# Expert gathers woven earlier, and in steps of two rows, into the sample mixers of a two-layer trunk

**Profiler page.** How to read it: one execution, slowest core, us unless ns; L and a number is a source line. 1 busy time by engine, 2 the same in 40 slices (tenths; PEclk the granted TensorE clock), 3 DMA queues, 4 the chain that set the end, 5 groups by cost and what they waited for, 6 DMA issues and landing times.

```text
span 3408.0 us, 27773 instructions
## 1 busy us (share of the span) xinstructions
PE 1982.8 (58%) x10194; PEld 1172.5 (34%) x10194; DVE 1769.4 (52%) x3951; ACT 360.0 (11%) x801; POOL 1720.4 (50%) x1540
## 2 busy tenths in 40 slices
PE   6876566666894340246878766666893000047787
PEld 4655455553561230241233155553570000001111
DVE  2421568884129788992001468884138788840000
ACT  2221021111110100000010011111210000000000
POOL 0000046443333677886655656443433777766665
PEclk7877677776897565578999987787896555579999
DMA  6554479555776899889999988555775899999998
GB/s 228 175 179 172 173 260 345 165 173 197 251 270 245 294 388 345 302 302 349 358 347 365 341 302 325 173 161 195 269 280 181 285 368 373 357 368 360 356 361 319
DMA packets 249063, 959.26 MB, mean 281 GB/s; under 512 B 32352, under 2 KB 33504, under 8 KB 231136
## 3 DMA queue, kind: packets, MB, share of 16 engines
q0 software_dynamic: 221184, 805.40, 65.2%
q1 hardware_dynamic: 19584, 142.62, 11.4%
q10 hardware_dynamic: 8160, 9.46, 0.8%
HBM read 955.01 MB, written 2.36 MB: 281 GB/s over the span
## 4 chain that ended last, share of the span: by engine, by line
PE 24%; POOL 23%; DVE 21%; DMA 16%; issue 12%; ACT 2%; ACTq 0%; another core or an unknown queue 0%; POOLq 0%; DVEq 0%
POOL sb_ring L467 23%; PE pb L488 16%; DMA sb_ring<-in_peer_v,sb_idxT 9%; PE pv L488 7%; DVE sb_ring L1782 6%; DMA sb_ring<-in_peer_u,sb_idxu 4%; PE pb L491 1%; DVE sb_pos L1694 1%; ACT sb_big L968 1%; DMA sb_wring<-in_w_q_blocks 1%; DVE sb_big L1481 1%; DVE sb_big L1689 1%; ACT sb_hT L968 1%; DVE sb_big L1353 1%; DVE sb_big L1500 1%
## 5 line engine op out<-in xcount | busy, mean ns | idle before, releaser
L467 POOL DMA_INDIRECT sb_ring<-in_peer_u,sb_idxu x768 | 977.3, 1272 | 947.8 <-DVE sb_gatew L1754 429.3
L467 POOL DMA_INDIRECT sb_ring<-in_peer_v,sb_idxT x768 | 742.9, 967 | 720.2 <-PE pv L488 464.3
L1782 DVE CUSTOM_DVE_ANT_0 sb_ring<-sb_ring,sb_h 128x1024 f32<-128x1024 f32 x768 | 916.4, 1223 | 152.0 <-DMA sb_ring<-in_peer_u,sb_idxu 114.3
L488 PE MATMUL pv<-sb_ring,sb_wcol 128*32 128x512 f32 x3072 | 750.9, 651 | 179.2 <-DMA sb_ring<-in_peer_v,sb_idxT 139.5
L488 PE MATMUL pb<-sb_hT,sb_wring 128*128 128x256 f32 (+1 forms) x2304 | 450.9, 360 | 159.1 <-ACT sb_cinP L968 63.2
L488 PEld LDWEIGHTS pb<-sb_hT,sb_wring 128*128 128x128 f32 x2304 | 393.6, 217 | 235.5 <-issue 72.8
L488 PEld LDWEIGHTS pv<-sb_ring,sb_wcol 128*32 128x32 f32 x3072 | 134.8, 114 | 733.9 <-DMA sb_ring<-in_peer_v,sb_idxT 488.9
L488 PE MATMUL pb<-sb_big 128*128 128x128 f32 (+2 forms) x1888 | 263.6, 313 | 112.1 <-DVE sb_big L1481 79.1
L488 PEld LDWEIGHTS pb<-sb_big 128*128 128x128 f32 (+1 forms) x1888 | 256.8, 223 | 124.1 <-DVE sb_big L1481 84.1
L491 PE MATMUL pb<-sb_cst,sb_dots 128*128 128x128 f32 x6 | 2.6, 426 | 404.4 <-DVE sb_dots L1788 400.4
L1795 DVE COPY sb_accv<-pv 128x1024 f32<-128x1024 f32 x6 | 7.3, 1225 | 386.7 <-PE pv L488 377.2
(11 more groups left out here) (213 smaller groups left out, 1684.7 us busy)
## 6 DMA issues: line engine op xcount, KB each, us to landing
sb_wring<-in_w_mod_blocks SPq DMA_DIRECT2D x48, 1024.0 KB
sb_wring<-in_w_in_blocks SPq DMA_DIRECT2D x40, 1024.0 KB
sb_wring<-in_w_q_blocks SPq DMA_DIRECT2D x32, 1024.0 KB
sb_wring<-in_w_out_blocks SPq DMA_DIRECT2D x16, 1024.0 KB
sb_ring<-in_peer_u,sb_idxu POOLq DMA_INDIRECT x768
sb_ring<-in_peer_v,sb_idxT POOLq DMA_INDIRECT x768
sb_keysT<-in_keysT ACTq DMA_DIRECT2D x2, 1024.0 KB
sb_cst<-in_cst ACTq DMA_DIRECT2D x1, 1545.0 KB, 11.1
```

What stands on the lines that cost most here:

```text
L467: pool.indirect_dma_start(ring[:, j, :], None, a["tab_" + kind][l_of(q)], bass.IndirectOffsetOnAxis(ap=of, axis=0)).then_inc(rows_in[j], 16)
L488: return nc.tensor.matmul(out, lhsT, rhs, start=start, stop=stop)
L1782: dve.tensor_tensor_reduce(out=ring[:, j, :], in0=ring[:, j, :], in1=h2[:, t, :], scale=1.0, scalar=0.0, op0=ALU.mult, op1=ALU.add, accum_ ...
```

**Old kernel.**

| what | value |
| --- | --- |
| time, median of 3 runs | 3406.99 us (3393.53 to 3419.72) |
| profiled execution, its time | 3409.84 us |
| its span | 3408.0 us |
| TensorE matmuls busy | 1982.8 us (58%) |
| VectorE busy | 1769.4 us (52%) |
| GpSimd busy | 1720.4 us (50%) |
| HBM traffic, mean | 281 GB/s, 959.26 MB |
| gathers from the u table | 768, 1272 ns of GpSimd each |
| gathers from the v table | 768, 967 ns of GpSimd each |

**Computes.**

```python
def block(args):
    xb, ib, gb = args
    act = jax.nn.gelu(jnp.einsum('ted,td->te', jnp.take(u_tab, ib, axis=0), xb).astype(f32),
                      approximate=False)
    w = (gb * act).astype(x.dtype)
    return jnp.einsum('te,ted->td', w, jnp.take(v_tab, ib, axis=0))
...
y = jnp.concatenate([y_ssd, y_gdn, y_fn, y_att], axis=-1) @ p['w_out']
x = x + g1 * y
h2 = rmsnorm(x, p['norm2_w']) * (1.0 + sc2) + sh2
x = x + g2 * peer(h2, p['peer_w_q'], p['peer_keys'], p['peer_u'], p['peer_v'])
```

**Modification.** Three constants of the weave change. A u step was four rows (half a ring) and is now two; a v step stays at four. Costs are counted in half rings, so that a u step counts 0.5. The target that the passed weight is compared with is now scaled by `AHEAD`: in the prompt mixers all of the weight, in the sample mixers 0.78 of it, so that there all woven work is due when 78 per cent of the weight has passed. In the weights of a sample mixer (476 in all) the u rows were due by 238 and are due by 186; the v rows were due by 476 and are due by 371. The stages' weights in order: norm1 8, proj 99, scal 12, pre 8, intra0 53, intra1 53, scan 45, fnet 5, attp 9, att0 15, att1 15, out 34, query 72, topk0 24, topk1 24.

```diff
 HB = 4
 STEP = 2 * HB
+UB = 2
+AHEAD = (1, 0.78)
 STEPS = SLOTS // STEP
...
-                own += [("u", q, t, i, i + 1, (h,)) for i in range(STEPS) for h in range(2)]
+                own += [("u", q, t, i, i + 1, (h,)) for i in range(STEPS) for h in range(STEP // UB)]
...
-        total, steps, past, n = sum(w for _, w in pts), sum(it[0] in ("u", "v", "modblocks") for it in own), 0, 0
+        cost = {"u": UB / HB, "v": 1, "modblocks": 1}
+        total, steps, past, n = AHEAD[UNITS[u][0]] * sum(w for _, w in pts), sum(cost.get(it[0], 0) for it in own), 0, 0
         for k, w in pts:
             past += w
-            ran = sum(it[0] in ("u", "v", "modblocks") for it in own[:n])
-            while n < len(own) and (own[n][0] not in ("u", "v", "modblocks") or ran + 1 <= past / total * steps + 1e-6):
+            ran = sum(cost.get(it[0], 0) for it in own[:n])
+            while n < len(own) and (own[n][0] not in cost or ran + cost[own[n][0]] <= min(1, past / total) * steps + 1e-6):
                 if own[n][0] in ("gelu", "end", "modsum") and not isinstance(k, str):
                     break
-                ran += own[n][0] in ("u", "v", "modblocks")
+                ran += cost.get(own[n][0], 0)
                 n += 1
...
-        main.append(("u", q, t, 0, STEPS, (0, 1)))
+        main.append(("u", q, t, 0, STEPS, range(STEP // UB)))
...
-                        for j in range(h * HB, h * HB + HB):
+                        for j in range(h * UB, h * UB + UB):
```

**Effect.** Change in run time: +0.99%.

The changed kernel takes 3438.66 us (median of 10 runs, 3426.62 to 3458.24) against 3405.69 us of the kernel before on the same chips: a ratio of 1.0099, 95% interval 1.0074 to 1.0124. It is about 33 us slower, outside the forecast range of 3345 to 3430 us. The profiled execution has a span of 3442.8 us.

What follows compares the result with a forecast made beforehand. Sample mixers were taken as bound by their serial TensorE, VectorE and ScalarE chain, layer 1's prompt mixer by gathers. About -3 us per sample mixer and -8 in the prompt mixer, with some hiding about -19, gave 3388 us, 3345 to 3430.

Steps and rivals of the forecast that it cites:

- About 8 v half-steps: Second chunk stage, per sample mixer: these come and some 7 of 8 u half-steps go, forecast at -10 us.
- nearly 5 more between scan and output projection: Scan to output projection, per sample mixer: nearly 5 v half-steps more in the chain, forecast at +13 us.
- 16 more gathers in the projection: Projection, per sample mixer: 16 gathers of 0.52 MB more, spare transfer room for most of it, forecast at +6 us.
- Two more u half-steps in the first chunk stage (intra0): First chunk stage, per sample mixer: it gets 2 u half-steps more, forecast at +9 us.
- Seven to eight v half-steps less in the query stage: Query stage, per sample mixer: about 7.7 v half-steps of 1.85 us each leave the chain, forecast at -14 us.
- no last v step and sum at the mixer's close: End of each sample mixer: the last v half-step and the tile's sum no longer close it, forecast at -7 us.
- Steps of two even out the ring in the prompt mixer: Prompt mixer of layer 1: steps of two rows free the ring more evenly, a third of 22 us, forecast at -8.
- The strongest way to the other side: Projection transfer-bound, chunk and scan v steps fully in chain, no prompt mixer gain: about 3440 us; slower by over 1%: 0.16.

**Why the prediction was wrong.**

The forecast was 3388 us, a little faster; the kernel takes 3438.66 us, 33 us more than before.

The main cause, shown by a run: the v rows of the sample mixers drawn forward, which TensorE takes out of the ring of gathered rows. A kernel with the changed kernel's steps of two, its u rows and its early gelu (the step between a tile's u rows and its v rows), but with the v rows at the weights of before, took 3356.33 us (ratio 0.9895); the changed kernel stands at 1.0099. The v rows alone are 2.0%, about 69 us. Per sample mixer 28 of the 128 v rows leave the choice of experts, which takes 66.6 us with them and without them, because it runs on VectorE and v rows on TensorE; 28 leave the query stage, which gets 8.8 us shorter; the close of the mixer, 6.7 us, goes. In their place 32 come at once ahead of the scan, where they hold the mixer for 44.6 us more (55.6 against 11.0 us), and 24 more come in the scan, attention and output stages, with a few us. Spread instead of in a burst they cost as much: that kernel took 3432.61 us. Work was moved from where the chain hides it to where the chain waits for it, in the burst at the pace of the gathers, 1.40 us a row.

The rest adds up, as steps from one kernel to the next: u steps of two rows alone -0.6% (22 us), u rows drawn forward +0.8% (27 us), the gelu one stage earlier -1.2% (41 us), the v rows drawn forward +2.0% (69 us); in sum +1.0%, the 33 us measured. The gelu can stand earlier only because the u rows do; taken together these two gave some 14 us, barely clear of the noise, and the v rows turned a gain into a loss.

Point by point, per sample mixer:

- About 8 v half-steps (of four rows each) were forecast to come into the second chunk stage (intra1) in place of u rows, at 1.85 to 3.69 us of TensorE each, -10 us in that stage, and nearly 5 more between scan and output projection, +13: together +3. This is the step that failed. v rows need the gelu, and the schedule lets it run only at a stage's end; the 32 rows could not stand inside the stage. The stage fell by 6.4 us (74.2 to 67.8), but from its end to attention 81.9 us became 102.1, and attention and output took 4.0 more: +18. The row was priced by its matmuls, 0.46 to 0.92 us, where a row that the mixer has to wait for cost 1.40 us: after the eight rows in the ring every further one has to be gathered first.
- 16 more gathers in the projection, forecast at +6 because its transfers seemed to have room: measured +18.4 us, and +2.7 in the two short stages behind. This step failed too. Its 332 GB/s were read from a window (530 to 600 us) of which the projection filled only the first half; the projection itself already moved 384 GB/s and issued 44 gathers in 75 us, and the changed kernel does the same (386 GB/s, 44 gathers), only for longer. It also asked for the wrong limit: with half of the projection's weight bytes left out the time did not move (3435.66 us). VectorE was 71.69 us of 75 busy and GpSimd issued almost without a wait; which of the two set the pace no run shows. 18.4 us for 16 rows are 1.15 us a row, against 1.14 us from one u product to the next.
- Two more u half-steps in the first chunk stage (intra0), forecast +9: measured -1.4. That stage hides up to some 38 rows; with 14 of the rows moved there from the projection it grew by 16 us and the kernel stayed at 3441.32 us.
- Seven to eight v half-steps less in the query stage, -14, and no last v step and sum at the mixer's close, -7: measured -10.5 and -6.7. Right, but for the size of the first.
- Steps of two even out the ring in the prompt mixer, -8: its first 420 us kept their rate (337 against 335 GB/s), and the whole of it took 844.0 us for 848.8, but 855.2 with the steps of two as the only change, so this gain is not shown. The steps do help, by 22 us in all; where, and by which wait, was not isolated.

The strongest way to the other side had been named with its time, 3440 us: a crowded projection and v rows in full in the chain. It came about nearly to the us, in part by luck: the projection was crowded, but not in its transfers, and the v rows stood in the chain at the pace of the gathers and not at their matmuls' 3.69 us a step. Slower by over 1% had 0.16 of the chances; the measured 0.99% lies on that line.

**What to carry to other kernels.**

Background work woven into a serial chain has a price that depends on the stage, not on the work: in this kernel nothing for a v row beside the choice of experts, which runs on another engine, 0.3 us in the query stage (8.8 us for 28 rows), and 1.40 us where the chain had to wait for the row to be gathered. So draw a table of what each stage hides before moving work, and leave the work in a stage that hides it even if that stage is the last. Where a step between two phases of the work (here the gelu) can run only at certain points, count what becomes due behind it: a pace that ignores the gate turns into a burst.

**What the hardware showed unexpectedly.**

A gather's issue on GpSimd has no fixed length: those of v rows took 963 ns on average in the changed kernel, those of u rows 1252 ns. GpSimd's timeline of the changed kernel in the projection:

```profile
499.00 1.87 POOL L470 DMA_INDIRECT sb_ring<-in_peer_u,sb_idxu  x1 [0.30 <-issue]
501.17 1.98 POOL L470 DMA_INDIRECT sb_ring<-in_peer_u,sb_idxu  x1 [0.31 <-issue]
503.46 0.94 POOL L470 DMA_INDIRECT sb_ring<-in_peer_u,sb_idxu  x1 [0.30 <-issue]
504.70 0.94 POOL L470 DMA_INDIRECT sb_ring<-in_peer_u,sb_idxu  x1 [0.30 <-issue]
```

From 498.84 to 503.42 us VectorE runs four u products back to back, and the two issues beside them take 1.87 and 1.98 us; the next two stand beside the convolution's products of 0.36 and 0.5 us and take 0.94, as all do in the burst, where VectorE is idle. So the u rows that cost VectorE 1.14 us each seem also to slow the engine that fetches the next ones; no run tested it. The Trainium skill, "SBUF — State Buffer", section "SBUF: two separate sides", says that a VectorE instruction with two SBUF inputs and a GpSimd one that reads SBUF exclude each other on a shared pair of ports; the issues beside the u products agree with it; the two beside the convolution's products, four of five of which read two SBUF tensors as well, show no delay.

The DMA engines were busy throughout the projection, and still bandwidth was not the limit: 386 GB/s at a DMA share of 1.00, and 343 GB/s with as many gathers in the same 75 us when half of the weights were left out. The Trainium skill, "Perfetto Trace Analysis", section "Roofline", puts the ceiling of a core whose neighbour is idle at about 435 GB/s; no window shown here reaches it.
